# One load of the first token window in f32 with its norm taken on chip, the short convolution's branch first in the gates' stage, and a PSUM pair for each recurrence gate

## The diff under test

The first window's `xT` loads and the eight `xt0` tiles go. Instead its 16 channel chunks are loaded once, as f32 with channels on partitions (`xf`, ten buffers, 512 KB each). ScalarE squares each chunk and converts the odd ones to bf16 into `xT`; VectorE adds the squares up (`wacc`) and converts the even ones. TensorE sums over the partitions by eight small matmuls (`stats`). The projections `lx` 0 and 1 and the two `rs` matmuls move behind more pieces. Each gate has two PSUM banks of its own, `gx` follows `ga` at once, and the projections `lx` share one pair of banks instead of two. In the gates' stage the short convolution's half comes first, and the output projection waits for the last block of `merged` only at its last k-step.

```diff
+PRE[2][1:1] = [("rs", 0, 0)]
+PRE[2][3:3] = [("rs", 0, 1)]
...
         def lx_bank(i):
-            return 2 * (i % 2)
+            return 4 if i == 1 else 0
...
-                elif i < NPRE + 2:
-                    pe.wait_ge(lx_scaled, i - 1)
+                elif i < NPRE + 1:
+                    pe.wait_ge(lx_scaled, i)
                 else:
-                    pe.wait_ge(lx_copied, i - 1 - NPRE)
+                    pe.wait_ge(lx_copied, i - NPRE)
...
+                    if i == 0:
+                        if k % 2 == 0:
+                            pe.wait_ge(even_cast, k // 2 + 1)
+                        else:
+                            pe.wait_ge(odd_cast, k // 2 + 1)
...
-                    last = pe.matmul(ps[:, 4 + g, :], lhsT=(gwa, gwx)[which][:, i % 8, :],
+                    last = pe.matmul(ps[:, 2 + 2 * which + g, :], lhsT=(gwa, gwx)[which][:, i % 8, :],
...
-            for s in range(3):
-                for p in PRE[s]:
-                    piece(p)
-                if s < 2:
-                    lx_project(s)
+            for p in PRE[0] + PRE[1]:
+                piece(p)
+            lx_project(0)
+            pe.wait_ge(cv_done, 2)
+            pe.wait_ge(wacc_done, KC - 1)
+            stats(wacc, 4, 8)
+            for p in PRE[2][0:4]:
+                piece(p)
+            lx_project(1)
+            piece(PRE[2][4])
...
                 if i >= 1:
+                    pe.wait_ge(tanh_done, 2 * i - 1)
+                gate_matmul(i, 0)
+                if i >= 1:
                     pe.wait_ge(tanh_done, 2 * i)
...
-                gate_matmul(i, 0)
-                for p in PLAN[i][0]:
-                    piece(p)
-                pe.wait_ge(tanh_done, 2 * i + 1)
                 gate_matmul(i, 1)
-                for p in PLAN[i][1]:
+                for p in PLAN[i][0] + PLAN[i][1]:
                     piece(p)
...
-                    project(0, slab_view(("in", 20 + j), 16), hT, KC, col=2, w0=br * 128)
+                    project(0, slab_view(("in", 20 + j), 16), hT, KC, col=2, w0=(1 - br) * 128)
...
-                        pe.wait_ge(ylg_done, 8)
+                        pe.wait_ge(z_done, 24)
...
-            pe.wait_ge(merged_done, 16)
+            pe.wait_ge(merged_done, 15)
...
+                        if n == 0 and k == KC - 1:
+                            pe.wait_ge(merged_done, 16)
...
+            def chunk_squares(k):
+                b, use = xf_of(k)
+                act.wait_ge(xf_in[b], 16 * use)
...
+                dst = wacc if k == 0 else wsq[k % 2]
+                act.activation(out=dst[:, :], in_=xf[b][:, :], func=AF.Square).then_inc(wsq_done, 1)
+                if k % 2 == 1:
+                    act.activation(out=xT[:, k, :], in_=xf[b][:, :], func=AF.Copy).then_inc(odd_cast, 1)
...
+            def chunk_sum(k):
+                if k >= 1:
+                    dve.wait_ge(wsq_done, k + 1)
+                    if k >= 2:
+                        dve.wait_ge(wacc_done, k - 1)
+                    dve.tensor_tensor(out=wacc[:, :], in0=wacc[:, :], in1=wsq[k % 2][:, :], op=ALU.add).then_inc(wacc_done, 1)
+                if k % 2 == 0:
+                    b, use = xf_of(k)
+                    dve.wait_ge(xf_in[b], 16 * use)
+                    dve.tensor_copy(out=xT[:, k, :], in_=xf[b][:, :]).then_inc(even_cast, 1)
...
-            for m in range(4):
-                load_xT(m)
...
+                sp.dma_start(out=xf[b][:, :], in_=xpT_d[0, :, k, :]).then_inc(xf_in[b], 16)
```

More of the change, by code:

```diff
@@ L58, in piece_plan @@
     pre = [[rest.pop(0) for _ in range(7)], [rest.pop(0) for _ in range(3)], [rest.pop(0) for _ in range(3)]]
-    pre[1] += [("rs", 0, 0), ("rs", 0, 1)]
     plan = [[[], [], []] for _ in range(NU)]
@@ L77 @@
 PRE, PLAN = piece_plan()
-PIECES = [p for ps_ in PRE for p in ps_] + [p for u in PLAN for s in u for p in s]
+PRE[2][1:1] = [("rs", 0, 0)]
+PRE[2][3:3] = [("rs", 0, 1)]
+PIECES = PRE[0] + PRE[1] + PRE[2] + [p for u in PLAN for s in u for p in s]
 PIECE_NO = {p: n for n, p in enumerate(PIECES)}
@@ L135, in result_order @@
         order += [piece(p) for p in PRE[s]]
-        if s < 2:
-            order.append((("lx", s), ()))
+        if s == 1:
+            order += [(("lx", 0), ()), (("ws",), ())]
+        if s == 2:
+            order.insert(-1, (("lx", 1), ()))
     for i in range(NU):
[L139 to L142, removed]
+        order += [(("ga", i), ()), (("gx", i), ())]
+        order += [piece(p) for p in PLAN[i][0] + PLAN[i][1]]
         if i + 2 < NU:
@@ L253, in build_program @@
         sacc0 = at("sacc_m", [128, 9 * 128], F32, R_D + O_RS)
-        xt0 = [at("xt0_%d" % i, [128, D], F32, R_D + 8192 * i) for i in range(4)]
+        xf = [at("xf%d" % i, [128, 1024], F32, R_D + (4096 * i if i < 8 else O_XT + 4096 * (i - 8))) for i in range(10)]
+        wsq = [at("wsq%d" % i, [128, 1024], F32, R_E + 3 * SLAB + 4096 * i) for i in range(2)]
+        wacc = at("wacc", [128, 1024], F32, R_D + O_RS)
         wst = [at("wst%d" % i, [128, 8, 256], F32, R_Y + 32768 + 8192 * i) for i in range(2)]
@@ L295, in build_program @@
         wst_in = [sem("wst_in%d" % i) for i in range(2)]
-        xt0_in = [sem("xt0_in%d" % i) for i in range(4)]
+        xf_in = [sem("xf_in%d" % i) for i in range(10)]
         xt_in = sem("xt_in")
@@ L306, in build_program @@
         w_scaled = sem("w_scaled")
+        wsq_done, odd_cast = sem("wsq_done"), sem("odd_cast")
         ssq, ss2, wrms_done = sem("ssq"), sem("ss2"), sem("wrms_done")
@@ L317, in build_program @@
         const_done = sem("const_done")
+        wacc_done, even_cast = sem("wacc_done"), sem("even_cast")
         macc_done, mrs_done, mdg_done, h_done = sem("macc_done"), sem("mrs_done"), sem("mdg_done"), sem("h_done")
@@ L347, in slab_view, with xf_of, xT_use @@
             return slab[SLOT[SLAB_NO[key]]][:, :].rearrange("p (k n) -> p k n", k=k)
+        def xf_of(k):
+            if k < 2:
+                return 8 + k, 1
+            return (k - 2) % 8, (k - 2) // 8 + 1
+        def xT_use(m):
+            return 1 if m < 10 else 2
         def lx_bank(i):
-            return 2 * (i % 2)
+            return 4 if i == 1 else 0
         def wo_view(m):
@@ L420, in lx_project @@
                 elif i == 1:
-                    pe.wait_ge(scc_out, 3)
-                    pe.wait_ge(cv_done, 1)
-                elif i < NPRE + 2:
-                    pe.wait_ge(lx_scaled, i - 1)
+                    pe.wait_ge(cv_done, 2)
+                    pe.wait_ge(wrms_done, 1)
+                elif i < NPRE + 1:
+                    pe.wait_ge(lx_scaled, i)
                 else:
-                    pe.wait_ge(lx_copied, i - 1 - NPRE)
+                    pe.wait_ge(lx_copied, i - NPRE)
                 if w == 0:
@@ L431, in lx_project @@
                 for k in range(KC):
-                    if w < NWIN and c == 0 and k % 4 == 0:
+                    if i == 0:
[3 more added lines that the diff above has]
+                            pe.wait_ge(odd_cast, k // 2 + 1)
+                    elif 1 <= w < NWIN and c == 0 and k % 4 == 0:
                         m = 4 * w + k // 4
-                        pe.wait_ge(xT_in[m % 6], 16 * (m // 6 + 1))
+                        pe.wait_ge(xT_in[m % 6], 16 * xT_use(m))
                     for h in range(2):
@@ L483, in tensor_program @@
                 if i >= 1:
+                    pe.wait_ge(tanh_done, 2 * i - 1)
+                gate_matmul(i, 0)
+                if i >= 1:
                     pe.wait_ge(tanh_done, 2 * i)
                 else:
-                    pe.wait_ge(cv_done, 2)
-                gate_matmul(i, 0)
-                for p in PLAN[i][0]:
-                    piece(p)
-                pe.wait_ge(tanh_done, 2 * i + 1)
+                    pe.wait_ge(lx_scaled, 2)
                 gate_matmul(i, 1)
-                for p in PLAN[i][1]:
+                for p in PLAN[i][0] + PLAN[i][1]:
                     piece(p)
@@ L513, in tensor_program @@
                         if j == 0:
-                            pe.wait_ge(z_done, 24)
+                            pe.wait_ge(ylg_done, 8)
                     else:
                         pe.wait_ge(pm_done, j)
-                    project(3, slab_view(("oc", j // 2), 8), (ylgT, zT)[br], 8, w0=((j % 2) * 2 + br) * 128)
+                    project(3, slab_view(("oc", j // 2), 8), (zT, ylgT)[br], 8, w0=((j % 2) * 2 + 1 - br) * 128)
             def wo_stats(g):
@@ L542, in tensor_program @@
                         pe.wait_ge(wo_added, n - 5)
+                    elif n < 3:
+                        pe.wait_ge(sig_done, 32)
                     else:
-                        pe.wait_ge(sig_done, 32)
                         pe.wait_ge(pm_done, 16)
@@ L670, in tile_squares, with first_rms @@
             def tile_squares(n):
[L672 to L679, removed]
+                t = n % 8
+                act.wait_ge(xt_in, 16 * (n - 7))
+                if n == 8:
```

(115 more changed lines are left out.)

## The program it belongs to

```
h = rmsnorm(x, g_mix);  p = h @ w_in          # lru_x, lru_gate, sc_b, sc_c, sc_v, gate_lru, gate_sc
xc = causal_dwconv(lru_x, lru_conv_w) + lru_conv_b
r = sigmoid(xc @ wa + ba);  i = sigmoid(xc @ wx + bx)       # block-diagonal
a = exp(-8 * softplus(-lam) * r)
u = sqrt(1 - a*a) * (i * xc);  y_t = a_t * y_(t-1) + u_t    # the recurrence
y_lru = (gelu(lru_gate) * y) @ lru_w_out
y_sc  = (sc_b * causal_dwconv(sc_c * sc_v, sc_conv_w)) @ sc_w_out
merged = sigmoid(gate_lru) * y_lru + sigmoid(gate_sc) * y_sc
x = x + merged @ w_o
h = rmsnorm(x, g_ffn);  u = causal_dwconv(h @ ffn_w_up, ffn_conv_w)
x = x + (silu(u_gate) * u_val) @ ffn_w_down;  return rmsnorm(x, g_final)
```

## Baseline

| what | value |
|---|---|
| time, median of 3 runs | 2032.48 us |
| profiled execution: time; span of its slowest core (6) | 2038.54 us; 2037.0 us |
| busy: TensorE, VectorE, ScalarE | 1906.2, 1060.2, 758.6 us |
| start to the first piece's matmuls | about 60 us |
| recurrence, with pieces | about 60 to 637 us |
| gates' stage, output projection, feed-forward layer | about 637 us to the end |
| each `xT` load (12 of them) and each `xt` tile (24) | 1024 KB written |
| idle of the output projection's matmuls behind `merged` | 3.3 us |

### One profiled run, no edit

One profiled execution on the slowest core, in us unless ns is written; L12 is line 12 of the kernel. 1 busy time (PEld: TensorE's weight loads), 2 busy tenths in 40 slices (PEclk: granted clock), 3 DMA queues, 4 the chain that ended last, 5 costly groups with the idle time before them and its releaser, 6 DMA issues.

```text
span 2037.0 us, 30455 instructions; the slowest of 8 cores (2025.0 to 2037.0 us)
## 1 busy us (share of the span) xinstructions
PE 1906.2 (94%) x11658; PEld 1157.6 (57%) x11732; DVE 1060.2 (52%) x1206; ACT 758.6 (37%) x871; POOL 113.7 (6%) x196
## 2 busy tenths in 40 slices
PE   1769999898998999999999999999999999999997
PEld 0434545454555666666666656565565655656666
DVE  4437788888773111111356454545635456355547
ACT  4258877766884001111122322231221322313233
POOL 0000000000000000000000000000000000000035
PEclk9977899999998999999999999999999999999998
DMA  9975764324534334333646434343353432534404
GB/s 252 216 215 158 143 148 124 63 37 80 92 63 110 63 73 94 75 71 63 145 94 108 83 63 83 69 87 74 63 93 74 83 71 54 104 72 74 83 1 166
DMA packets 41710, 197.84 MB, mean 97 GB/s; under 512 B 3936, under 2 KB 18528, under 8 KB 20832
## 3 DMA queue, kind: packets, MB, share of 16 engines
q0 software_dynamic: 19008, 136.85, 37.4%
q1 hardware_dynamic: 22560, 59.05, 8.9%
HBM read 324.33 MB, written 8.39 MB: 163 GB/s over the span
## 4 chain that ended last, share of the span: by engine, by line
PE 76%; DVE 11%; ACT 5%; DMA 4%; issue 3%; SPq 1%; DVEq 0%; ACTq 0%; POOLq 0%; POOL 0%
PE ps L595 29%; PE ps L372 16%; PE ps L615 12%; PE ps L548 6%; PE ps L442 5%; PE ps L410 4%; DMA xt<-xw 3%; DVE xc L990 2%; PE ps L642 2%; DVE rr L1068 2%; DMA xm<-xmT 1%; DVE ii L1061 1%; DVE ab L970 1%; DVE ii L1057 1%; DVE sb_c L936 1%
## 5 line engine op out<-in xcount | busy, mean ns | idle before, releaser
L595 PE MATMUL ps<-h2T,slab 128*128 128x342 bf16 x4128 | 600.6, 307 | 0.0
L595 PEld LDWEIGHTS ps<-h2T,slab 128*128 128x128 bf16 x4128 | 399.9, 97 | 200.5 <-issue 2.9
L410 PE MATMUL ps<-hT,slab 128*128 128x342 bf16 (+1 forms) x1456 | 241.0, 323 | 21.8 <-DMA slab<-w_inp 7.1
L615 PE MATMUL ps<-gated,slab 128*128 128x512 bf16 x1125 | 247.2, 379 | 1.4
L372 PE MATMUL ps<-hT,slab 128*128 128x342 bf16 x1536 | 230.5, 308 | 0.0
L1186 DVE TENSOR_TENSOR xr<-ps,xr 128x1024 f32<-128x1024 f32 x144 | 172.2, 1220 | 98.1 <-PE ps L615 98.1
L1153 DVE SCALAR_TENSOR_TENSOR acv<-upv,par_s,acv 128x1024 f32<-128x1024 f32 x88 | 112.8, 1281 | 196.1 <-ACT acv L877 196.1
L410 PEld LDWEIGHTS ps<-hT,slab 128*128 128x128 bf16 x1456 | 147.5, 102 | 114.3 <-issue 31.6
L372 PEld LDWEIGHTS ps<-hT,slab 128*128 128x128 bf16 x1536 | 149.5, 97 | 75.8
L615 PEld LDWEIGHTS ps<-gated,slab 128*128 128x128 bf16 x1152 | 112.7, 98 | 134.7
L442 PE MATMUL ps<-xT,wlx 128*128 128x512 bf16 x749 | 179.7, 400 | 2.1 <-DMA xT<-xpT 0.5
(11 more groups left out here) (134 smaller groups left out, 1836.9 us busy)
## 6 DMA issues: line engine op xcount, KB each, us to landing
slab<-w_up POOLq DMA_DIRECT2D x44, 1024.0 KB, 8.1
slab<-w_inp POOLq DMA_DIRECT2D x36, 1024.0 KB, 9.6
xt<-xw SPq DMA_DIRECT2D x24, 1024.0 KB, 13.7
slab<-w_dn POOLq DMA_DIRECT2D x22, 1024.0 KB, 8.8
xT<-xpT POOLq DMA_DIRECT2D x12, 1024.0 KB, 18.9
xm<-xmT SPq DMA_DIRECT2D x16, 514.0 KB, 15.2
xs<-xmT SPq DMA_DIRECT2D x48, 171.0 KB, 3.4
wst<-w_lx SPq DMA_DIRECT2D x8, 1024.0 KB, 16.8
```

Of the source, the lines that this page charges most:

```text
L410: last = pe.matmul(ps[:, bk, 0:c1 - c0], lhsT=wv[:, k, w0:w0 + 128], rhs=hT[:, k, c0:c1], start=(k == 0), stop=(k == KC - 1))
L595: last = pe.matmul(ps[:, 3 * wi + g, 0:GW], lhsT=wv[:, k, wi * 128:wi * 128 + 128], rhs=h2T[:, g, k, :], start=(k == 0), stop=(k == KC - 1))
L615: last = pe.matmul(ps[:, d0 + nb, :], lhsT=wd[cl // 2][:, cl % 2, m * 128:(m + 1) * 128], rhs=gated[H % 2][:, cl, nb * 512:(nb + 1) * 512] ...
```

## Forecast, written ahead of the run

Full DMA engines were taken to bound the start (97 to 124 us), with TensorE behind it at a granted clock of 0.80. Gains of 15 + 5 + 3 + 6 = 29 us gave 2003 us, range 1984 to 2022 in 8 of 10 cases.

## Measured

Faster: a run takes 0.74% less time than it did.

The kernel took 0.9926 times the time before, with a 95% interval of 0.991 to 0.9942: 2014.26, 2019.87 and 2019.93 us against a median of 2033.16 us, or about 2018 us. (Three more executions had one die at a lower clock, took 2101 to 2237 us and are left out of the ratio.) The change won 15 us where 29 were forecast; the profiled executions differ by 18.6 us (2038.54 and 2019.93 us), mostly because the one of the kernel before took 5 us more than its median.

The account below looks back on a forecast made before the run.

Parts of the forecast that it names:

- Two pairs of banks for the gates: Recurrence units: a bank pair per gate removes 7.1 us of gate matmuls waiting behind tanh; counted as 3 us.
- The rival: Projections: one bank pair turns 3.6 us slack into 2 us waits in 30 units, losing 60 us; slower had chance 0.06.
- More clock behind the start: Units up to about 290 us: clock above 0.80 shortens them, ScalarE capping it at some 10 us; counted 5 us.
- Four transfers out of the stretch with full DMA engines: Start, 97 to 124 us: removing 4.2 MB at 289 GB/s saves 14.5 us; counted 15 of 19.5 us of waits.
- The gates' stage in the other order: Gates' stage: short convolution first hides 4.0 us, late wait for the merged block most of 3.3 us; together 6 us.

## Afterwards

### Where the prediction failed, and where it held

The forecast was 2003 us, 1984 to 2022; measured were about 2018 us. Faster was right, and the measured time lies in the range, but the gain was half of what was forecast: 15 us (18.6 on the mean of the cores' spans) instead of 29. That the time fell into the range is partly luck: two terms had the wrong sign, and the other two came out 7.8 us larger than counted and made up for part of that. Main cause: the new start and the reordered gates' stage gave about the whole 29 us (19.2 and 9.6; on cores 0 to 3, which had the better clock in the trace before, 16.6 and 9.1), and the recurrence between them gave 10.2 us back. Of these, 7.9 us come from the recurrence's later units and from the gates' part: two PSUM pairs for the gates, `gx` directly behind `ga`, a single pair for the projections. It was forecast as a gain. With that part alone undone the kernel ran at 0.9887 of the time before instead of 0.9926, and the later 23 units at 335.4 instead of 343.3 us.

By the forecast's four terms, as means of the cores: start 19.2 us for 15, clock -2.5 us for 5, banks -7.7 us for 3, gates' stage 9.6 us for 6; together 18.6 for 29.

- **Two pairs of banks for the gates take away 7.1 us of waits, counted as 3 us: wrong sign, -7.9 us.** The step that failed is that a wait of TensorE taken away is time won. The waits behind tanh went, but in units such as 12 the next wait ends at the same moment whenever TensorE arrives: it ends with ScalarE's reading of an earlier piece. Two waits of 1.9 and 1.2 us became one of 3.4 us. Behind the joined one the granted clock was 0.50, and a piece of 16 matmuls took 4.75 us instead of 2.49. Over units 8 to 31 the clock was 0.978 with the new banks, 0.990 without, and TensorE idle for 24.9 instead of 22.4 us: 2.5 of the 7.9 us are idle time, the rest is slower matmuls.
- **The rival, that one pair of banks makes each projection wait for the reader of the one before it: true in three units out of 30.** With one pair, projections waited 2.1 and 4.8 us for the reader in units 22 and 23 on every core, which have no pieces of the short convolution to fill the time, and 2.3 to 4.0 us in unit 3 on six of eight cores; with two pairs none did. Unit 23 went from 14.0 to 17.0 us. Nearly everywhere else the slack of 3.6 us that was read from the trace before held. With the old order of gates and pieces but the new banks, the later units took 339.8 us: 4.4 us of the loss need only the banks, 3.5 us the order as well.
- **More clock behind the start, 5 us, capped by ScalarE: the time didn't come, -2.5 us.** The step that failed is that a higher clock would shorten these units. The forecast took its clock of 0.80 from core 6. Before the change the first eight units took 126.1 us on cores 0 to 3 (0.93 to 0.97) and 127.6 us on cores 4 to 7 (0.81 to 0.89), so the lower clock cost 1.5 us on the mean; after the change, at 0.95 to 0.97 on all cores, they took 129.4 us. What was called a cap was already near: ScalarE was busy for 110 of the 126.9 us, and for 111 of the 129.4, with two microseconds for a tile's square in each unit and 3.3 us for a slice of weights in four of them. With squares of 0.4 instead of 1.9 us in the changed kernel the units took 122.8 us. The 2.5 us lost come with the new start, as they are there with the new start alone (129.5 us). In these units ScalarE waited 6.8 us for its tiles to land after the change and 2.3 us before it; how the loss divides between its work and that landing was not tried.
- **Four transfers out of the stretch with full DMA engines are 14.5 us, counted as 15: right mechanism, size off.** The first gate matmul came 19.2 us earlier. Taking only these four loads out of the kernel before brought 10.0 us; adding four like transfers to the changed kernel, into HBM, cost 35.8 us. So the start does hang on the DMA engines, and bytes over bandwidth were too much for the loads alone. The other 9 us came with the rest of the new start: without the loads alone TensorE still stood 13.9 us for the first window's norm, while after the change it was busy for 26.9 of the 27 us from 97 to 124 us, with pieces and a projection to do. How these 9 us divide between the norm from chunks and the later place of the projection was not tried.
- **The gates' stage in the other order and the late wait for the last merged block, 6 us: right, and too small.** With the gates' stage put back as well as the gates' part, the stretch from the last gate to the end took 1422.4 instead of 1414.0 us, 8.4 us. The wait of 4.0 us for the last scan's product cost 1.65 us more than its length, as the 24 matmuls behind it took 5.34 us instead of 3.69; the forecast had no term for that.

### What to carry to other kernels

Before a wait is counted as a gain, look for the next one on the same engine: if that ends at a moment which another engine sets, the two only join, and the joined pause of TensorE can cost clock on top of its length (in unit 12, 4.75 us instead of 2.49 for the piece behind it). A second pair of PSUM banks is not free when it is taken from a buffer that covered another chain; here two units without pieces in between showed it on every core. The Trainium skill (Perfetto Trace Analysis, Optimizing Tensor Performance, Matmuls) advises to rotate independent groups of matmuls through different banks; here all eight banks were in use either way, and the rotation that the gates gained and the projections lost cost 4.4 us with the old order and 7.9 us with `gx` directly behind `ga`, so the measurement decides against it in this place.

### What the runs showed of the hardware

A pause of TensorE of some microseconds could have a tail that no idle time shows. Behind 3.4 us of waiting a group that takes 2.49 us took 4.75 us at a granted clock of 0.50, behind 4.0 us one of 3.69 us took 5.34 us, and behind 4.8 us a projection of 7.07 us took 8.76 us; behind two waits of 1.9 and 1.2 us in unit 12 nothing was slower on any core. The length of the wait alone did not decide it. With the gates' part undone, behind 2.45 us in unit 23 (1.5 us in the unit before it) the projection took 8.1 to 8.8 us on all eight cores (granted clock 0.54 in 2.1 us of it, core 3). With the old order and the new banks, behind 3.3 us in unit 12, four of eight cores lost nothing (18.2 us) and the others 1.3 to 2.9 us; in the changed kernel seven of eight lost some.

Converting transfers from HBM into HBM filled the DMA engines like those into SBUF, but moved 143 instead of 223 GB/s together with what ran beside them, which was not the same in the two kernels, and delayed the start by 35.8 us where taking the originals out brought 10.0 us.
